# Two-layer decoder trunk in float32 on one core: x also loaded transposed, more clock-keeping products around the router, first projection of layer 1 begun after one tile

**Profile.** One profiled execution on the slowest core, in us unless ns is written; L12 is line 12 of the kernel. 1 busy time (PEld: TensorE's weight loads), 2 busy tenths in 40 slices (PEclk: granted clock), 3 DMA queues, 4 the chain that ended last, 5 costly groups with the idle time before them and its releaser, 6 DMA issues.

```text
span 1272.3 us, 14270 instructions
## 1 busy us (share of the span) xinstructions
PE 1194.2 (94%) x5396; PEld 521.8 (41%) x5396; DVE 286.8 (23%) x760; ACT 210.1 (17%) x486; POOL 85.6 (7%) x126
## 2 busy tenths in 40 slices
PE   7999999999998999987999799999999998999985
PEld 6876533333332333333446445633333332333332
DVE  3424311111111111113134844411111111111113
ACT  1401111011010101111124641111011010100111
POOL 0000100000000000000001340100000000000000
PEclk9999999999998999998999999999999998999998
DMA  9964599999999999999973017499999999999993
GB/s 356 411 265 166 198 423 416 429 429 428 427 429 427 428 429 428 429 428 393 275 237 133 1 47 289 175 426 417 428 429 429 428 428 427 428 429 428 429 428 148
DMA packets 51195, 451.40 MB, mean 355 GB/s; under 512 B 4192, under 2 KB 8480, under 8 KB 26576
## 3 DMA queue, kind: packets, MB, share of 16 engines
q1 hardware_dynamic: 47728, 439.44, 84.2%
q0 software_dynamic: 2704, 9.23, 2.1%
q10 hardware_dynamic: 720, 2.12, 0.4%
HBM read 447.63 MB, written 3.15 MB: 354 GB/s over the span
## 4 chain that ended last, share of the span: by engine, by line
PE 78%; DMA 11%; DVE 5%; ACT 4%; issue 2%; POOL 0%; SPq 0%; DVEq 0%; ACTq 0%
PE bank L766 30%; PE bank L777 14%; DMA ring<-in_l_expert_w_up 11%; PE bank L786 8%; PE bank L530 6%; PE bank L468 4%; PE bank L499 4%; ACT work L1108 2%; PE bank L767 1%; PE bank L490 1%; PE bank L839 1%; PE bank L453 1%; PE bank L652 1%; PE bank L621 1%; PE bank L778 1%
## 5 line engine op out<-in xcount | busy, mean ns | idle before, releaser
L766 PE MATMUL bank<-ring,work 128*64 128x512 f32 x1024 | 460.9, 603 | 19.2 <-DMA ring<-in_l_expert_w_up 12.8
L767 PE MATMUL bank<-ring,work 128*64 128x512 f32 x1024 | 461.0, 604 | 4.2 <-issue 4.2
L766 PEld LDWEIGHTS bank<-ring,work 128*64 128x64 f32 x1024 | 137.0, 139 | 322.0 <-issue 319.8
L777 PE MATMUL bank<-ring,work 128*64 128x512 f32 x512 | 230.5, 593 | 6.2 <-DVE work L1565 6.2
L778 PE MATMUL bank<-ring,work 128*64 128x512 f32 x512 | 230.5, 593 | 0.0
L1565 DVE TENSOR_TENSOR work<-work,bank 128x256 f32<-128x256 f32 x64 | 26.9, 421 | 627.1 <-ACT work L1100 626.6
L767 PEld LDWEIGHTS bank<-ring,work 128*64 128x64 f32 x1024 | 137.1, 139 | 11.0 <-issue 11.0
L786 PE MATMUL bank<-work 64*128 64x512 f32 x512 | 127.2, 615 | 9.9 <-DVE work L1593 2.1
L1104 ACT ACTIVATE work<-bank 128x512 f32<-128x512 f32 x62 | 37.0, 597 | 590.0 <-PE bank L767 590.0
L777 PEld LDWEIGHTS bank<-ring,work 128*64 128x64 f32 x512 | 69.6, 137 | 147.2 <-issue 140.0
L417 POOL COPY work<-work 128x512 f32 x62 | 38.3, 618 | 803.9 <-PE bank L767 758.2
(11 more groups left out here) (242 smaller groups left out, 748.3 us busy)
## 6 DMA issues: line engine op xcount, KB each, us to landing
ring<-in_l_expert_w_gate SPq DMA_DIRECT2D x64, 2048.0 KB, 21.5
ring<-in_l_expert_w_up SPq DMA_DIRECT2D x64, 2048.0 KB, 25.8
ring<-in_l_expert_w_down SPq DMA_DIRECT2D x64, 2048.0 KB, 28.3
ring<-in_l_w_in SPq DMA_DIRECT2D x9, 2048.0 KB, 21.7
ring<-in_l_w_out SPq DMA_DIRECT2D x2, 2048.0 KB, 20.5
ring<-in_l_w_out SPq DMA_DIRECT2D x8, 512.0 KB, 16.0
ring<-in_l_w_in SPq DMA_DIRECT2D x2, 1024.0 KB, 8.8
work<-in_l_ln_g POOLq DMA_DIRECT2D x4, 512.0 KB, 10.6
```

What stands on the lines that cost most here:

```text
L766: mm(bank[4][0:64, :], window[:, k, :], wg[:, k, :], start=(k == 0), stop=(k == KT - 1))
L767: last = mm(bank[4][64:128, :], window[:, k, :], wu[:, k, :], start=(k == 0), stop=(k == KT - 1))
L777: mm(bank[6][0:64, :], hin[:, k, :], wd[:, k, 0:512], start=(k == 0), stop=(k == 3))
```

**Starting point.**

| what | value |
|---|---|
| median of 3 runs | 1273.9 us (1271.6 to 1274.57) |
| profiled execution, its own time | 1274.76 us |
| span of its profile | 1272.3 us |
| TensorE busy | 1194.2 us (94% of the span) |
| chain that ended last | TensorE 78%, DMA 11%, VectorE 5%, ScalarE 4% |
| TensorE clock granted, 115 to 120, 120 to 125, 125 to 130 us | 1.00, 0.65, 0.66 |
| the same, 600 to 606 us | 0.50 |
| DMA, 125 to 130 us, and 150 to 160 us | 0 and 397 GB/s |

**Task.**

```
def _even_mixer(x, w_in, ...):
    z = x @ w_in                       # (256 x 1024) @ (1024 x 2560)
    ...
    return jnp.concatenate([y_conv, y_lru], axis=-1) @ w_out

def _nsa_mixer(x, w_in, ...):
    z = x @ w_in                       # (256 x 1024) @ (1024 x 2608)
    ...
    return out @ w_out

def _hier_moe(x, w_rg, b_rg, w_re, b_re, w_gate, w_up, w_down):
    lg = (xf @ w_rg).astype(F32) + b_rg.astype(F32)
    g_star = jnp.argmax(lg, axis=-1)
    le = ((xf @ w_re).astype(F32) + b_re.astype(F32)).reshape(T, N_GROUPS, EXPERTS_PER_GROUP)
    pe = jax.nn.softmax(le[tok_ar, g_star], axis=-1)
    v, idx = lax.top_k(pe, TOP_K)
    ...
        h = jax.nn.silu(xb @ w_gate[eb]) * (xb @ w_up[eb])
        return h @ w_down[eb]

for layer in range(DEPTH):
    x = _layernorm(DN_ALPHA * x + mixers[layer](x), *norms1[layer])
    x = _layernorm(DN_ALPHA * x + _hier_moe(x, *moes[layer]), *norms2[layer])
```

**Patch.** It does five things. `x0T`, the input transposed by the host, is loaded in two halves straight into `xT0`, between four quarters of the first weight unit; the 16 transposes at the start and the four copies after them go, and the loads of `x_tok` and of all constants come after later units. Nine products of a zeroed block run at the very start. In the router there are 12 products instead of 10 ahead of the second tile's transposes, 3 new ones behind them, and 11 instead of 8 behind the position sums. In layer 1 the first projection of tile 0 stands between the transposes of the two tiles, and ScalarE copies tile 0 before the second tile's LayerNorm step. The arithmetic on the data is the same.

```
 # SyncE
-            sp.dma_start(ident, a["consts"][:, C_ID:C_ID + 128]).then_inc(S["ident_loaded"], 16)
-            sp.dma_start(x_tok[:, :, :], a["x"][0].rearrange("(t p) d -> p t d", p=128)).then_inc(S["x_loaded"], 16)
...
+                        for h in range(2):
+                            ks = slice(4 * h, 4 * h + 4)
+                            sp.dma_start(xT0[:, ks, :], a["x0T"][:, ks, :]).then_inc(S[f"x0T_half{h}"], 16)
+                            for q in (2 * h, 2 * h + 1):
+                                part = ring[:, 0, 1024 * q:1024 * q + 1024].rearrange("p (k c) -> p k c", k=2)
+                                sp.dma_start(part, src[:, 2 * q:2 * q + 2]).then_inc(full[0] if q == 3 else S[f"unit0_part{q}"], 16)
                         continue
                     load(base + n, src)
+                    if base + n == 2:
+                        sp.dma_start(x_tok[:, :, :], a["x"][0].rearrange("(t p) d -> p t d", p=128)).then_inc(S["x_loaded"], 16)
...
                     if base + n == 3:
-                        sp.dma_start(cst[:, 128:], a["consts"][:, 128:]).then_inc(S["consts_loaded"], 16)
+                        sp.dma_start(cst[:, :], a["consts"]).then_inc(S["consts_loaded"], 16)
 # GpSimd
+            pool.memset(hot, 0.0).then_inc(S["hot_zeroed"], 1)
 # TensorE
-            def keep_clock(n):
+            def keep_clock(n, b=6):
                 for _ in range(n):
-                    mm(bank[6][:, 0:128], ident, ident, start=True, stop=True)
+                    mm(bank[b][:, 0:128], ident, ident, start=True, stop=True)
...
             def mixer0():
-                pe.wait_ge(S["x_loaded"], 16)
-                for t in range(NT):
-                    for hf in range(2):
-                        for c in range(4):
-                            last = tr(bank[2 * t + hf][:, 128 * c:128 * c + 128],
-                                      x_tok[:, t, 512 * hf + 128 * c:512 * hf + 128 * c + 128], ident)
-                        last.then_inc(S["x0T_ps"], 1)
...
+                pe.wait_ge(S["hot_zeroed"], 1)
+                for _ in range(9):
+                    mm(bank[0][:, 0:128], hot, hot, start=True, stop=True)
+
+                w = ring[:, 0, :].rearrange("p (k c) -> p k c", k=KT)
                 for k in range(KT):
+                    if k % 4 == 0:
+                        pe.wait_ge(S[f"x0T_half{k // 4}"], 16)
+                    if k % 2 == 0 and k < 6:
+                        pe.wait_ge(S[f"unit0_part{k // 2}"], 16)
+                    if k == 6:
+                        pe.wait_ge(full[0], 16)
                     for m in range(4):
                         last = mm(bank[4 + m][:, 0:256], w[:, k, 128 * m:128 * m + 128], xT0[:, k, :], ...)
...
             def mixer1():
-                for t in range(NT):
-                    transpose_x(t, 3 + t)
-                pe.wait_ge(S["xT_evac"], 4 * 2)
...
-                project_in(0, 0)
-                project_in(0, 1)
+                for t in range(NT):
+                    transpose_x(t, 3 + t)
+                    pe.wait_ge(S["xT_evac"], 6 + 2 * t)
+                    project_in(0, t)
                 project_in(1, 0)
...
             def moe(L):
                 for t in range(NT):
                     if t:
-                        keep_clock(10)
+                        keep_clock(12)
                         transpose_x(t, 4 * L + t + 1)
+                        keep_clock(3, 1)
...
                 mm(bank[1][:, 64:96], ones, am[:, 1, :], start=False, stop=True).then_inc(S["pos_ps"], 1)
-                keep_clock(8)
+                keep_clock(11)
 # ScalarE
             def layernorm(q):
                 for t in range(NT):
+                    if t and q == 1:
+                        evac_T(xT1, S["xT_ps"], 4, S["xT_evac"], tiles=[0])
...
             def mixer1():
-                evac_T(xT1, S["xT_ps"], 4, S["xT_evac"])
+                evac_T(xT1, S["xT_ps"], 4, S["xT_evac"], tiles=[1])
 # host
+    arrays["x0T"] = np.transpose(x["x"][0].reshape(SEQ, KT, 128), (2, 1, 0))
```

More of the change, by code:

```diff
@@ L118, in program @@
         th = w_(11296, 1024).rearrange("p (c t) -> p c t", c=4)
+        hot = w_(11296, 128)
         xsT = w_(0, 8 * NPAD).rearrange("p (k s) -> p k s", k=KT)
@@ L170, in program @@
         S = {n: sem(n) for n in (
-            "x0T_ps x0T_act x0T_dve wbd_loaded ident_loaded unit0_half consts_loaded x_loaded params_loaded router_loaded rbias_loaded gb1_loaded gb2_loaded "
+            "hot_zeroed x0T_half0 x0T_half1 wbd_loaded unit0_part0 unit0_part1 unit0_part2 consts_loaded x_loaded params_loaded router_loaded rbias_loaded gb1_loaded gb2_loaded "
             "l1small_loaded pads_zeroed z0_done z0_act z0_dve xc_ready softplus_e softplus_done gate_ps gate_sig "
@@ L472, in mixer0 @@
             def mixer0():
-                pe.wait_ge(S["x_loaded"], 16)
-                for t in range(NT):
-                    for hf in range(2):
-                        for c in range(4):
-                            last = tr(bank[2 * t + hf][:, 128 * c:128 * c + 128],
-                                      x_tok[:, t, 512 * hf + 128 * c:512 * hf + 128 * c + 128], ident)
-                        last.then_inc(S["x0T_ps"], 1)
-                pe.wait_ge(S["unit0_half"], 16)
-                pe.wait_ge(S["x0T_act"], 2)
-                for k in range(KT):
[L484 to L488, removed]
+                pe.wait_ge(S["hot_zeroed"], 1)
+                for _ in range(9):
+                    mm(bank[0][:, 0:128], hot, hot, start=True, stop=True)
+                w = ring[:, 0, :].rearrange("p (k c) -> p k c", k=KT)
+                for k in range(KT):
+                    if k % 4 == 0:
[4 more added lines that the diff above has]
+                        pe.wait_ge(full[0], 16)
                     for m in range(4):
@@ L512, in mixer0 @@
                 pe.wait_ge(S["z0_dve"], 4)
+                pe.wait_ge(S["consts_loaded"], 16)
                 for t in range(NT):
@@ L891, in moe @@
                 expert_out(31, end=True)
-            pe.wait_ge(S["ident_loaded"], 16)
             mixer0()
@@ L924, in mixer0 @@
             def mixer0():
-                for b in (0, 2):
-                    act.wait_ge(S["x0T_ps"], b + 1)
-                    fn(xT0[:, 0:4, 64 * b:64 * b + 128], bank[b][:, :].rearrange("p (c t) -> p c t", c=4), ACT.Copy).then_inc(S["x0T_act"], 1)
                 act.wait_ge(S["softplus_e"], 1)
@@ L1203, in mixer0 @@
             def mixer0():
-                for b in (1, 3):
-                    dve.wait_ge(S["x0T_ps"], b + 1)
-                    v.tensor_copy(xT0[:, 4:8, 64 * b - 64:64 * b + 64], bank[b][:, :].rearrange("p (c t) -> p c t", c=4)).then_inc(S["x0T_dve"], 1)
                 dve.wait_ge(S["params_loaded"], 16)
```

**Outcome.** The edit saved 0.65% of the run time.

The changed kernel takes 1265.06 us (median of 4 runs, 1264.28 to 1265.9) against 1274.24 us for the kernel before (4 runs, 1271.6 to 1275.99). The ratio is 0.9935, with a 95% interval from 0.9918 to 0.9953: faster by 0.65%. The kernel before was run 21 more times beside the experiments and spread from 1269.55 to 1276.5 us.

The account below looks back on a forecast made before the run. TensorE was taken to set the pace in all three places changed, with the expert DMA stream starting only behind the first expert. Gains of 4.3 + 3.7 + 2.5 = 10.5 us, likeliest a little more, gave 1262.5 us, range 1257 to 1268 us.

Parts of the forecast that it names:

- the router's weighted by its chance: Router, both layers: filled idle ahead of the logits keeps the clock up; 5.6 us at 2 in 3, counted as 3.7 us.
- The second slow stretch stays: At the first expert: a slow stretch behind products of few columns, which the change leaves alone, stays.
- The start: Kernel start: transposes go, first projection starts at about 6.3 us and ends near 21 us instead of 25.38 us: 4.3 us won.
- Layer 1: Layer 1's first projection: starts 3.7 us earlier, with tile 1's transposes and a copy between: about 2.5 us won.
- Time won ahead of the expert stream shifts everything behind it: Expert stream of DMA: starts only behind the first expert, so time won ahead of it shifts everything behind it.
- the sum: Whole kernel: start, router and layer 1 gains added as 4.3 + 3.7 + 2.5 = 10.5 us.

Follow-up runs that it names:

- run 21: Not a label but a count: the kernel before, unchanged, was run 21 more times beside the experiments, from 1269.55 to 1276.5 us.
- a third kernel: The changed kernel without its added router products (10 for 12, none for 3, 8 for 11): 1266.27 us, ratio 0.9941.

**Why the prediction was right on the total and wrong in some of its parts.**

**What was measured, and its main cause.** Forecast were 1262.5 us with a range from 1257 to 1268 us (the terms give a gain of 10.5 us with the router's weighted by its chance and 12.4 us with it in full, and the forecast lies between); measured were 1265.06 us, 9.2 us below the kernel before. The main cause is that TensorE works for less time at its lower clock in stretches where it sets the pace. In the two profiles that are compared, 5.4 us of the 8.2 us between the spans lie in the two mixtures of experts (478.8 to 475.5 us and 477.4 to 475.3 us), where the time at the lower clock (granted 0.5, 1.2 GHz in place of 2.4) fell from 10.2 to 3.4 us per layer in the first 65 us. TensorE's busy time is 1194.2 us in both, so this gain cannot be read from it. Of the rest, 1.1 us come from the start and 2.1 us from layer 1's mixer; the end gave back 0.4 us. Over nine profiled kernels an expert stage took 472.8 to 473.4 us with no slow time in its first 65 us, 474.2 to 475.6 us with 3.4 us of it, 475.3 to 477.5 us with 6.8 us, and 477.4 to 478.8 us with 10.2 us: about half of the slow time comes back as time, as half speed would have it. Over the whole span the recorded time at the lower clock went from 57.8 to 44.8 us, and it was 38.8 us in the fastest of the kernels (14 zero products at the start, 1262.8 us).

**The router: right in the mechanism.** The prediction said that filling the idle time ahead of the logits keeps the clock up and brings the position sums 2.8 us sooner per layer. They came 3.0 and 2.9 us sooner, and the two expert stages took 3.3 and 2.1 us less. In six kernels with all or three of the added products, thus twelve passes of the router, the clock never fell at the logits; in three kernels without them it fell in five of six passes. With the router products alone the kernel took 1265.3 us (ratio 0.9941), with just the three behind the second tile's transposes 1265.6 us. The Trainium skill ("TensorE: Matmul & The Clock Gate", section "What's actually happening") says that the throttled state is the default and that activity releases it; the traces agree, with the nine zero products that open the changed kernel at half speed (4.21 us for their 18 records, where 20 records of the same size later take 2.48 us), and with a granted clock of 0.57 in 121 to 129 us before and 1.00 there after.

**"The second slow stretch stays": right in length here, missed as a rule.** The prediction took the slow stretch at each first expert as fixed, as the change leaves the work ahead of it alone. It lasted 3.4 us per layer before. With the change 3.4 us per layer are left, but they lie at layer 0's third expert (163 to 167 us) and still at layer 1's first; with the router products alone it lasted 6.8 us in layer 0 and was absent in layer 1, which made that layer's expert stage 4.7 us shorter than before. So this stretch is no constant: where it falls differently it weighs as much as the router's own term. In the changed kernel it happened to sum to what it was before, which is luck.

**The start: the step that failed by size.** The forecast was 4.3 us: projection from about 6.3 us, about 14 us long. Measured were 1.08 us. The first quarter of weights landed at 7.3 us, a microsecond later than forecast; from 3 to 5 us the split loads moved 233 GB/s where the whole load of x before moved 342 GB/s. And the projection took 16.89 us, 2.9 us more than forecast, because TensorE was at its lower clock until about 13.5 us (16.89 us are 3.1 us more than the 13.81 us of the next one of equal size, thus some 6.2 us at half speed): nine products of zeros end at 5.3 us, without having raised the clock, and 2.1 us of idle follow. With 14 such products the clock was up by the end of the ninth (an estimate from the lengths of the records), stayed up over a pause of 1.2 us, and the projection took 14.05 us and ended 2.86 us sooner; that kernel took 1262.8 us in two runs. In a third kernel nine products did raise the clock, and it fell again behind a pause of 2.5 us (projection 15.74 us). So two things stood against the forecast with nine products: the clock need not be up when they end, and where it was up it fell again behind the pause. That is where most of the forecast gain stayed; how often each happens, single executions do not show.

**Layer 1: larger at its place, then partly lost.** Forecast were 2.5 us from beginning layer 1's first projection after one tile; the projections ended 3.2 us sooner in the changed kernel, and 3.4 us sooner with the reordering alone, half of the slow stretch there (13.7 us) being gone as well. But of the 3.2 us 1.05 us were lost again in the attention, where two slow stretches of 3.4 us fell, at 699 to 703 and 706 to 710 us, and none before. Such stretches are no work of the reordering: with the added router products and the new start but the old order they stand at the same times.

**"Time won ahead of the expert stream shifts everything behind it": only nearly.** The first load that waits for the first expert's products was issued 5.6 us sooner in layer 0, and the layer ended 4.3 us sooner. TensorE then waited 1.3 us for gathered rows, and the slow stretch at the third expert held later loads back. Counted from the LayerNorm, the fourth such gate load came 76.8 us on before and 75.5 us on after, and it is this one, when the stream has become continuous, that goes with the length of the stage: over the nine kernels it came after 72.5 to 72.9 us where an expert stage took 472.8 to 473.4 us, after 73.9 to 75.6 us where it took 474.2 to 477.5 us, and after 76.7 to 76.8 us where it took 477.4 to 478.8 us.

**The parts do not add up, which the sum took for granted.** The added router products alone won 7.8 us; start and layer 1 together, without them, won 7.3 us (1266.3 us); all three won 9.2 us, and 8.0 to 8.5 us counted from the medians of before beside the experiments. Reordering layer 1 alone won 2.2 us. Beside the other two parts the router products are thus worth 1.2 us and not 7.8 us, and the other two beside them a quarter of a microsecond and not 7.3 us, differences within the spread of the runs. Each part shifts the others against the clock's falls, so the second part finds less left, or finds a new slow stretch. This also shows in the spread: 21 executions of the kernel before lie from 1269.55 to 1276.5 us, with mean clocks from 0.973 to 0.980 (those up to 1270.3 us at 0.978 to 0.980), and the four of the changed kernel have 0.982 to 0.985. The total was within its range in part by luck: a start that was forecast 3.2 us too high stood beside slow stretches that fell where they did by chance.

**What stays open.** Why the clock falls in the attention in one execution and not in another, and what makes four executions with the router products alone agree within 0.35 us when ten with the reordering alone differ by 6.4 us, no run here settles. Each kernel was profiled once, and the same kernel differs from run to run by up to 7 us (the kernel before) and 6.4 us (the reordering alone), so the sizes of the parts are those of single executions.

**What to carry to other kernels.**

Where TensorE waits for other engines, read the granted clock of the stretches behind the wait before pricing the wait itself: 0.8 us of idle ahead of 16 small products went with 3.4 or 6.8 us at half speed in five of six passes, and with three unread products in that gap none of twelve passes had it. Put such filler right up to the moment at which real work arrives; at a kernel's start let it run until the first operands land. Changes of a few microseconds in such a kernel are not to be summed from one trace: compare several executions, and test each part with and without the others.

**What the hardware showed that I had not expected.**

- At the start the granted clock reads 1.00 while the products run at half speed: 18 records of zero products in 4.21 us, against 2.48 us for 20 records of identity products of the same size later. Up to the first change that a trace of this case records, durations tell the clock. The Trainium skill ("TensorE: Matmul & The Clock Gate", section "What's actually happening") says that the point of transition varies from run to run; the traces agree: with equal starts the 18 records took 4.21, 4.21 and 3.88 us, and the first projection 16.89, 15.48 and 15.74 us.
- In the third of these kernels (new start and reordered layer 1, without the added router products) the clock rose during the nine zero products (3.88 us for 18 records). After 2.5 us without work and 0.5 us of the projection it fell and stayed down for 3.4 us. With 14 products the pause was 1.2 us and the clock held.
- A TensorE that is busy in every microsecond can be slowed too: from 132.6 us on the kernel before runs products of 64 columns and of one column without a pause, behind 0.6 us of idle, and the clock falls at 138.6 us. The stretch just ahead of the fall:

```profile
134.00:138.00 4.00, 4.00 (x38) 4.00 (x37) 1.49 (x8) 0.38 (x1) 0.00 (x0) 1.00 0.00 0
```
